# State-space stage: segment sums as differences of running sums, one diagonal product for both directions

## What was changed

The running sums of the decays (which the projection already computes for its tables) are kept in PSUM and split into two fp32r parts each; so is the logarithm of dt less the running sum. These numbers form a table of 64 columns for each tile. In the state-space stage the table is turned on TensorE, two tiles at a time, and put into a left and a right factor with rows of ones. A segment sum, with the logarithm of dt in it, is then one fp32r product over 32 rows with a right factor that ScalarE spreads over the heads, on top of an fp32r product of the identity with a bar that holds -1e30 outside the triangle. The two directions have a PSUM tile each; after the exponent VectorE adds them and multiplies the sum by C times B straight from PSUM, so that one diagonal product serves both directions and takes x as it is. The skip product and the output's last sum go from VectorE to GpSimd. The loops of this stage are written out, the first tile of each sequence leaves out the carried part and the last tile the forward state, and the merge of the attention's tables moves to tiles 1 and 2. In the first expert alone the tokens of the next are turned after the third chunk instead of the first.

```diff
@@ stage_project @@
+            act.wait_ge(pre, 10 + LOG_TERMS)
+            act.activation(w3[:], w2[:], ACT.Ln).then_inc(pre_exp, 1)
...
+        dve.tensor_scalar(w2[:], dt[:], TINY, None, ALU.max).then_inc(pre, 1)
+        dve.wait_ge(pre_exp, 5)
...
+        run = [ps[:, BANKS, 2 * NT * HEADS:3 * NT * HEADS], ps[:, BANKS + 1, 0:NT * HEADS]]
+        run = [of.rearrange("p (a t h) -> p a t h", a=NT // 2, h=HEADS) for of in run]
+        less = [w4[:, :, HEADS * d:HEADS * d + HEADS].rearrange("p (a t) h -> p a t h", t=2) for d in range(2)]
+        log = [w3[:, :, HEADS * d:HEADS * d + HEADS].rearrange("p (a t) h -> p a t h", t=2) for d in range(2)]
+        to = run_table(res)
+        for d in range(2):
+            dve.tensor_copy(to[:, :, :, d, 0, :].bitcast(F32R), run[d]).then_inc(run_step, 1)
+            dve.tensor_tensor(less[d], log[d], run[d], ALU.subtract).then_inc(run_step, 1)
+        for d in range(2):
+            dve.wait_ge(run_step, 2 * d + 2)
+            dve.tensor_tensor(to[:, :, :, d, 1, :].bitcast(F32R), run[d], to[:, :, :, d, 0, :], ALU.subtract).then_inc(run_step, 1)
+            dve.tensor_copy(to[:, :, :, d, 2, :].bitcast(F32R), less[d]).then_inc(run_step, 1)
+        for d in range(2):
+            dve.wait_ge(run_step, 2 * d + 6)
+            dve.tensor_tensor(to[:, :, :, d, 3, :].bitcast(F32R), less[d], to[:, :, :, d, 2, :], ALU.subtract).then_inc(run_step, 1)
+        dve.wait_ge(run_step, 10)
@@ stage_ssd, TensorE @@
-    def segments(t, s):
-        pe.wait_ge(rf_ready, t + 1)
-        pe.wait_ge(rb_ready, t + 1)
-        pe.wait_ge(e_ready, t + 1)
-        for half in range(2):
-            hs = slice(GH * half, GH * half + GH)
-            pe.matmul(seg[:, hs, :], tri[:, GT, :], rf[s][:, hs, :], start=True, stop=False)
-            mm = pe.matmul(seg[:, hs, :], tri[:, LT, :], rb[s][:, hs, :], start=False, stop=True)
-        mm.then_inc(seg_mm, 1)
...
+    def products(t):
+        s = t % 2
+        after(pe, w_ready, GROUPS * t)
+        for g in range(GROUPS):
+            mm = pe.matmul(cb[:, g, :], xb[s][:, SSM_W // P + g, :], xb[s][:, SSM_W // P + GROUPS + g, :],
+                           start=True, stop=True)
+        mm.then_inc(cb_mm, 1)
+        after(pe, stb_ready, t)
+        for g in range(GROUPS):
+            mm = pe.transpose(psb[:, g, :], xb[s][:, SSM_W // P + g, :], ident[:])
+        mm.then_inc(btok_mm, 1)
+    def segments(t, g):
+        q = GROUPS * t + g
+        if g == 0:
+            pe.wait_ge(spread_ready, HEADS * t + HEADS)
+        for d in range(2):
+            after(pe, e_ready, 2 * (q - 1) + d + 1)
+            at = slice(P // 2 * (t % 2) + P // 4 * d, P // 2 * (t % 2) + P // 4 * d + P // 4)
+            pe.matmul(seg[d][:], identr[:], bar[d][:], start=True, stop=False)
+            pe.matmul(seg[d][:], left[at, t // 2, :], spread[at, group(g), :], start=False, stop=True).then_inc(seg_mm, 1)
+    def body(t):
+        s = t % 2
+        if t + 1 < NT:
+            to_tokens(t + 1)
+        if not opens(t):
+            pe.wait_ge(sf_ready, carries(t - 1))
+            after(pe, off_scaled, offs(t - 1))
+            for g in range(GROUPS):
+                mm = pe.matmul(pso[:, group(g), :], xb[s][:, SSM_W // P + GROUPS + g, :], Sf[:, group(g), :], start=True, stop=True)
+            mm.then_inc(off_mm, 1)
+        pe.wait_ge(btok_ready, t + 1)
+        pe.wait_ge(xst_ready, 2 * t + 2)
+        if not closes(t):
+            after(pe, sf_ready, carries(t - 1))
+            for g in range(GROUPS):
+                mm = pe.matmul(psf[:, group(g), :], btok[s][:, g, :], xst[s][:, 0, group(g), :], start=True, stop=True)
+            mm.then_inc(sf_mm, 1)
+        after(pe, stb_ready, t)
+        for g in range(GROUPS):
+            mm = pe.matmul(pss[:, group(g), :], btok[s][:, g, :], xst[s][:, 1, group(g), :], start=True, stop=True)
+        mm.then_inc(sb_mm, 1)
+        if t + 1 < NT:
+            segments(t + 1, 0)
+        pe.wait_ge(xtok_ready, t + 1)
+        after(pe, yo_ready, t)
+        for g in range(GROUPS):
+            pe.wait_ge(w_ready, GROUPS * t + g + 1)
+            for h in range(GH * g, GH * g + GH):
+                mm = pe.matmul(psy[:, h, :], W[s][:, h, :], xtok[s][:, h, :], start=True, stop=True)
+        mm.then_inc(y_mm, 1)
+        if t + 1 < NT:
+            products(t + 1)
+            segments(t + 1, 1)
...
+    for k in range(NT // 2):
+        to, at = (pso, 0) if k == 0 else (psy, k - 1) if k < 5 else (psf, 0)
+        mm = pe.transpose(to[:].rearrange("p h e -> p (h e)")[:, P * at:P * at + P], runs[:, k, :], ident[:])
+        if k in (0, NT // 2 - 1):
+            mm.then_inc(turn_mm, 1)
+    to_tokens(0)
+    pe.wait_ge(ident_ready, 1)
+    pe.wait_ge(bars, 2)
+    pe.wait_ge(sides, 2)
+    segments(0, 0)
+    products(0)
+    segments(0, 1)
+    pe.wait_ge(sides, 6)
+    for t in range(NT):
@@ stage_ssd, ScalarE @@
-    def scaled(t, s):
-        act.wait_ge(y_mm, t + 1)
-        for d in range(2):
-            for h in range(HEADS):
-                mul = act.mul(xdt[s][:, d, h, :], psx[:, HD * h:HD * h + HD], dt[:, bass.ds(t, 1), HEADS * d + h])
-        mul.then_inc(xd_ready, 1)
-    def exponent(t, s):
-        act.wait_ge(seg_mm, 2 + t + 1)
-        act.wait_ge(w_ready, 2 * t + 2)
-        act.activation(E[s][:].rearrange("p g h l -> p (g h) l"), seg[:], ACT.Exp).then_inc(e_ready, 1)
...
+    def exponents(t, g):
+        q = GROUPS * t + g
+        after(act, w_ready, q - 1)
+        for d in range(2):
+            act.wait_ge(seg_mm, 2 * q + d + 1)
+            act.activation(E[q % 2][:, d], seg[d][:], ACT.Exp).then_inc(e_ready, 1)
+    def spreads(t):
+        of = rows(t)
+        after(act, seg_mm, 4 * (t - 2) + 4)
+        for h in range(HEADS):
+            act.mul(spread[of, h, :], right[of, t // 2, :], picks[of, h:h + 1]).then_inc(spread_ready, 1)
+    def body(t):
+        exponents(t, 1)
+        if t + 1 < NT:
+            tokens(t + 1)
+        act.wait_ge(sb_mm, t + 1)
+        act.copy(stb[:, t, :, :], pss[:]).then_inc(stb_ready, 1)
+        if t + 1 < NT:
+            exponents(t + 1, 0)
+            states(t + 1)
+        if t + 2 < NT:
+            spreads(t + 2)
+        if t == MERGE[0]:
+            for i in range(2):
+                act.wait_ge(merge_step, 2 + i)
+                act.activation(ex2[i], ex2[i], ACT.Exp).then_inc(merge_exp, 1)
...
@@ stage_ssd, GpSimd @@
+    def weighted(t):
+        s = t % 2
+        pool.wait_ge(xtok_ready, t + 1)
+        after(pool, sb_mm, t - 1)
+        for d in range(2):
+            pool.tensor_tensor(xst[s][:, d], xtok[s][:], over(wdt[:, d, t, :]), ALU.mult).then_inc(xst_ready, 1)
+    def skipped(t):
+        s = t % 2
+        after(pool, y_out, t - 1)
+        pool.tensor_tensor(xskip[s][:], xtok[s][:], over(dsk[:]), ALU.mult).then_inc(skip_ready, 1)
+    def out(t):
+        pool.wait_ge(yo_ready, t + 1)
+        pool.wait_ge(skip_ready, t + 1)
+        pool.tensor_tensor(res["y"][:, t, :].rearrange("p (h e) -> p h e", e=HD), yo[t % 2][:], xskip[t % 2][:], ALU.add).then_inc(y_out, 1)
+    for d, of in ((0, LE), (1, GE)):
+        pool.tensor_scalar(bar[d][:], tri[:, of:of + 1, :].broadcast_to([P, GH, P]), -1.0, -NEG, ALU.add, ALU.mult).then_inc(bars, 1)
+    weighted(0)
+    pool.wait_ge(comb_out, 16 * COMB)
+    for t in range(NT):
+        if t + 1 < NT:
+            weighted(t + 1)
+        skipped(t)
+        out(t)
@@ stage_ssd, VectorE @@
-        for d in range(2):
-            dve.tensor_tensor(W[s][:, d].rearrange("p (g r) l -> p g r l", g=GROUPS), E[s][:],
-                              cb[s][:, d].unsqueeze(2).broadcast_to([P, GROUPS, GH, P]), ALU.mult).then_inc(w_ready, 1)
...
+    def side(ks, of):
+        for to, by, plus in ((left, ones_c, sums_c), (right, sums_c, ones_c)):
+            dve.tensor_scalar(to[:, ks, :].rearrange("p k s -> p (k s)"), of, by, plus, ALU.mult, ALU.add).then_inc(sides, 1)
+    def weights(t, g):
+        q = GROUPS * t + g
+        e = E[q % 2]
+        dve.wait_ge(e_ready, 2 * q + 2)
+        dve.tensor_tensor(e[:, 0], e[:, 0], e[:, 1], ALU.add).then_inc(both_ready, 1)
+        dve.wait_ge(both_ready, q + 1)
+        dve.wait_ge(cb_mm, t + 1)
+        after(dve, y_mm, t - 1)
+        dve.tensor_tensor(W[t % 2][:, group(g), :], e[:, 0], cb[:, g:g + 1, :].broadcast_to([P, GH, P]), ALU.mult).then_inc(w_ready, 1)
+    def body(t):
+        s = t % 2
+        if not opens(t):
+            dve.wait_ge(off_mm, offs(t))
+            after(dve, y_out, t - 1)
+            dve.tensor_tensor(yo[s][:], pso[:], over(ex[:, FROM_START, t, :]), ALU.mult).then_inc(off_scaled, 1)
+            if not closes(t):
+                dve.tensor_tensor(Sf[:], Sf[:], over(ex[:, ALL_F, t, :]), ALU.mult).then_inc(sf_scaled, 1)
+        weights(t, 1)
+        if not closes(t):
+            dve.wait_ge(sf_mm, carries(t))
+            if opens(t):
+                dve.tensor_copy(Sf[:], psf[:]).then_inc(sf_ready, 1)
+            else:
```

(195 more changed lines are left out.)

83 lines of the change are left out of this document (10 added, 73 removed).

## The program it belongs to

```python
a_cs = jnp.cumsum(dtc * A.reshape(g, r), axis=2)
xdt = xc * dtc[..., None]
diff = a_cs[:, :, :, None] - a_cs[:, :, None, :]
Lm = jnp.exp(jnp.where(tri, diff, -jnp.inf))
cb = jnp.einsum('bclgn,bcsgn->bclsg', Cc, Bc)
y_diag = jnp.einsum('bclsgr,bcsgrp->bclgrp', cb[..., None] * Lm, xdt)
decay_to_end = jnp.exp(a_cs[:, :, -1:] - a_cs)
states = jnp.einsum('bclgn,bclgr,bclgrp->bcgrpn', Bc, decay_to_end, xdt)
# scan over chunks: prev * exp(a_cs[-1]) + states
y_off = jnp.einsum('bclgn,bcgrpn,bclgr->bclgrp', Cc, prev_states, jnp.exp(a_cs))

y_f = ssd_scan(xh, dt_f, A[0], Bg, Cg)
y_b = rev(ssd_scan(rev(xh), rev(dt_b), A[1], rev(Bg), rev(Cg)))
y = y_f + y_b + d_skip[:, None] * xh
```

## Where the time went without the edit

| what | us |
|---|---|
| median of 3 runs (lowest, highest) | 3495.39 (3494.06, 3496.69) |
| the profiled execution, its own time | 3490.89 |
| its span in the profile | 3489.1 |
| PE busy in the span | 3369.8 |
| DVE busy | 2344.5 |
| ACT busy | 1898.4 |
| POOL busy | 432.2 |

### Profiler output for the unedited kernel

How to read it: one execution, slowest core, us unless ns; L and a number is a source line. 1 busy time by engine, 2 the same in 40 slices (tenths; PEclk the granted TensorE clock), 3 DMA queues, 4 the chain that set the end, 5 groups by cost and what they waited for, 6 DMA issues and landing times.

```text
span 3489.1 us, 60146 instructions
## 1 busy us (share of the span) xinstructions
PE 3369.8 (97%) x20362; PEld 3091.4 (89%) x20362; DVE 2344.5 (67%) x3853; ACT 1898.4 (54%) x3331; POOL 432.2 (12%) x410
## 2 busy tenths in 40 slices
PE   8999989899959999999999999999999999999997
PEld 6889889678849999898999989899998989999996
DVE  5522167897677677676767767676776767676687
ACT  4222167443336556565656656565665656566576
POOL 0011056443210000000000000000000000000013
PEclk9999989999979999999999999999999999999999
DMA  4234254234347777777777777777777777777786
GB/s 160 93 103 161 87 120 118 67 123 168 124 173 231 242 234 237 235 237 240 234 243 234 237 236 236 238 236 242 236 238 237 235 237 234 246 234 228 236 287 233
DMA packets 247665, 712.43 MB, mean 204 GB/s; under 512 B 53601, under 2 KB 68897, under 8 KB 247233
## 3 DMA queue, kind: packets, MB, share of 16 engines
q1 hardware_dynamic: 230400, 650.54, 58.1%
q0 software_dynamic: 17088, 59.53, 6.0%
HBM read 648.00 MB, written 61.96 MB: 203 GB/s over the span
## 4 chain that ended last, share of the span: by engine, by line
PE 70%; DVE 1%; DMA 0%; POOL 0%; issue 0%; POOLq 0%; ACT 0%; DVEq 0%
PE moe_gu L2050 32%; PE moe_gu L2051 14%; PE moe_dns L2062 5%; PE moe_dns L2064 5%; PE moe_dnp L2065 5%; PE moe_dnp L2066 5%; PE moe_dns L2063 5%; PE moe_dns L2038 0%; PE moe_dns L2039 0%; DMA moe_xg_p<-tmp_h,moe_grow_p 0%; DVE rtr_found L2405 0%; DVE rtr_affT L2407 0%; DVE rtr_found L2403 0%; POOL moe_rstd L2023 0%; POOL moe_xg_s L1950 0%
## 5 line engine op out<-in xcount | busy, mean ns | idle before, releaser
L2050 PE MATMUL moe_gu<-moe_xgT,moe_whi 128*128 128x384 f32 x5632 | 1619.2, 361 | 1.2 <-DVE moe_xgT L2279 1.2
L2257 DVE TENSOR_TENSOR moe_wlo<-moe_raw,moe_whi 128x1024 fp32r<-128x1024 f32 x1056 | 1291.8, 1224 | 459.1 <-ACT moe_whi L2149 454.3
L2051 PE MATMUL moe_gu<-moe_xgT,moe_wlo 128*128 128x192 f32 x5632 | 1408.2, 250 | 0.0
L2149 ACT CAST moe_whi<-moe_raw 128x1024 fp32r<-128x1024 f32 x1056 | 1105.6, 1047 | 386.3 <-PE moe_dnp L2066 380.3
L2051 PEld LDWEIGHTS moe_gu<-moe_xgT,moe_wlo 128*128 128x128 f32 x5632 | 1075.7, 191 | 0.6
L2050 PEld LDWEIGHTS moe_gu<-moe_xgT,moe_whi 128*128 128x128 f32 x5632 | 1057.3, 188 | 2.1 <-DVE moe_xgT L2279 1.4
L1959 POOL DMA_INDIRECT tmp_acc<-moe_og_s,moe_srow_s x15 | 24.3, 1617 | 2074.0 <-ACT moe_og_s L2182 1936.1
L2062 PE MATMUL moe_dns<-moe_whi,moe_hid 128*128 128x512 f32 x704 | 275.9, 392 | 0.0
L2065 PE MATMUL moe_dnp<-moe_whi,moe_hid 128*128 128x512 f32 x704 | 275.6, 392 | 0.0
L2064 PE MATMUL moe_dns<-moe_wlo,moe_hid 128*128 128x512 f32 x704 | 275.6, 391 | 0.0
L2066 PE MATMUL moe_dnp<-moe_wlo,moe_hid 128*128 128x512 f32 x704 | 275.5, 391 | 0.0
(11 more groups left out here) (319 smaller groups left out, 4391.5 us busy)
## 6 DMA issues: line engine op xcount, KB each, us to landing
moe_raw<-in_w_ffn SPq DMA_DIRECT2D x1056, 512.0 KB, 4.1
res_early<-in_w_in SPq DMA_DIRECT2D x10, 1024.0 KB, 5.4
tmp_qkT<-prj_share POOLq DMA_DIRECT2D x24, 256.0 KB, 2.6
res_early<-tmp_qkT SPq DMA_DIRECT2D x16, 384.0 KB, 6.8
res_early<-tmp_xbc SPq DMA_DIRECT2D x12, 512.0 KB, 3.8
res_early<-in_x SPq DMA_DIRECT2D x12, 512.0 KB, 5.8
tmp_h<-res_early SPq DMA_DIRECT2D x12, 512.0 KB, 2.6
tmp_acc<-res_early SPq DMA_DIRECT2D x12, 512.0 KB, 4.1
```

The costliest lines, as they stand in the source:

```text
L2050: pe.matmul(out[:, a, 0:2 * CAP], whi[c][:, j, :], x, start=(j == 0), stop=False)
L2051: mm = pe.matmul(out[:, a, 0:CAP], wlo[c][:, j, :], x[:, 0:CAP], start=False, stop=(j == KD - 1))
L2149: act.copy(whi[c][:], raw[c][:]).then_inc(hi_done, 1)
L2257: dve.tensor_tensor(wlo[c][:], raw[c][:], whi[c][:].bitcast(F32), ALU.subtract).then_inc(lo_done, 1)
```

## Forecast, written ahead of the run

PE and DVE fill the state-space stage; tiles fall to 8.5 us, saving 32 us; about 4 us of prologue is added, most of a 2.39 us wait removed: net about 31 us, 3464 us, range 3450 to 3480.

## Measured

Change in run time: -1.1%.

| kernel | median us (lowest, highest) | ratio to before, 95% interval |
|---|---|---|
| before, beside the changed kernel | 3496.03 (3494.06, 3496.69) | |
| changed | 3457.83 (3456.82, 3462.09) | 0.9894 [0.9877, 0.9911] |

The account below looks back on a forecast made before the run.

Parts of the forecast that it names:

- Its frame: State-space stage: twelve tiles of about 11.2 us, none hidden; PE busy 44.00 and DVE 44.31 of 46 us.
- twelve equal tiles of 11.2 us: State-space stage: each tile goes from about 11.2 to 8.5 us, 12 x 2.7 = 32 us saved.
- the segment products: State-space stage, PE: from 4.4 us a tile to 1.9 us, eight fp32r products starting 0.235 us apart.
- the waits: State-space stage: chain PE, exponent, sum, product, PE crosses engines; 8.5 us a tile though no engine needs more than about 7.
- The prologue: Before the stage's first tile: the table, its turning and the first spreads add about 4 us.
- The wait for the first expert's gather: First expert: the later token turn removes most of the 2.39 us in which PE waits for its gather.
- The logarithm and the table in the projection: Projection: both should hide under its matmuls.
- The way to the other side: State-space stage: ACT sets the pace at 12 us a tile, prologue adds 6 us; 3509 us; slower had chance 0.03.

## Review

### Why the prediction was right, and where its sum was not

The forecast was 3464 us, 31 us less than before; measured were 3457.83 us, 38.2 us less. Its frame held: the state-space stage lies open on the time, two engines fill it, and the change relieves both.

**The main cause of the gain.** From the first diagonal product to the last the stage takes 95.0 instead of 127.8 us, 32.8 us less, because PE lost half of its diagonal products (45.4 to 24.1 us) and, in the same change, DVE's busy time fell from about 10.8 to 5.2 us a tile (44.31 of 46 us at 11.24 us a tile, 14.75 of 25 us at 8.85 us). Either alone brings much less. In the changed kernel with its diagonal products made twice, the stage takes 115.9 us and the kernel 3485.1 us, with PE busy throughout and 10.65 us a tile. In the kernel before with half its diagonal products, the stage takes 118.0 us and the kernel 3486.5 us, with DVE 96% busy over it (114.73 of 120 us). So one relief takes 11.9 or 9.8 us off the stage, and both take 32.8 us; in the time of the whole kernel, 3493.4 us before and 3457.8 us changed, it is 8 or 7 us and 36 us.

**A part that the forecast had no term for.** It counted twelve equal tiles of 11.2 us. One step, from the fourth tile to the fifth, took 16.4 us before, because PE waited 3.88 us for DVE to clear the carried state between the sequences and then ran at a mean granted clock of 0.57 for 4 us; the others took 11.1 us. Now it takes 8.0 us, and the others 8.75 us. So about 5.3 of the 32.8 us are this gap, and the rest is the shorter tile. The gap is also gone with the diagonal products made twice, and still there in the kernel before with half of them; which piece of the change closed it (the loops written out, the clearing left out, the merge moved) no run separates.

**The step that failed: the segment products.** The forecast took them from 4.4 to 1.9 us a tile, with the 0.235 us that the fp32r products of the mixing stage need each. They take 0.425 us each here, 3.4 us for the eight of a tile. Nor were they 4.4 us before: that was busy time, in which neighbouring records overlap, and from start to start the four fp32 products took 3.4 us as well (eight records 0.43 us apart). So the change to fp32r saved PE nothing. The cause is that products over 128 rows alternate with products over 32 rows. With all of them over 128 rows, and the exponent taken at scale 0 since the sums are then wrong, they start 0.235 us apart and the kernel takes 3443.7 us; with the exponent at scale 0 and the rows as changed it takes 3460.7 us. With the two 128-row products before the two 32-row ones, the sums unchanged, the kernel takes 3446.5 us and a group of four 1.17 instead of 1.79 us: about 0.38 us for the two changes that are gone, and about 0.24 us because the two 32-row products, on different rows, run together. The Trainium skill states a cost of changing in "TensorEngine Tiling (Array Packing)", section "Key Properties": "Changing tiling mode (not just tile) drains the TensorE". These runs agree, at about 0.19 us for each change (0.425 less 0.235 us).

**What cancelled it: the waits.** Because a chain of exponent, sum and product crosses the engines, the forecast put 1.5 us of waits on top of 7 us of work and came to 8.5 us a tile. There are no such waits: PE is busy in 25.00 of 25.00 us, at 8.85 us a tile in steady state. The exponents of one group are taken while PE works on the state products. From the first tile's diagonal products to the last tile's (642.6 to 735.3 us) a tile takes 8.4 us on average, less than 8.85 us because the tiles at the ends of the sequences leave out products. So the forecast met the number by luck: two errors of about 1.5 us a tile had opposite signs, and the gap between the sequences lay unnoticed in its 11.2 us.

**The prologue** was to cost 4 us. From the first product of the stage to the first diagonal product it took 18.4 us (624.2 to 642.6) against 16.7 us (626.7 to 643.4) before, so 1.7 us. The wait for the first expert's gather, 2.39 us, is gone, but in the profiled pair this expert is only 0.7 us shorter (104.6 instead of 105.3 us), since its first 4 us ran at the lower clock after the change and at the full one before. In two other traces of the changed kernel's form that began the experts at the full clock (the reordered segment products, and the exponent at scale 0) the experts took 2466.2 us in all, 2.6 us less than the 2468.8 us before, as expected of the wait. The logarithm and the table in the projection show no cost: TensorE's first product of the attention output starts at 455.5 us instead of 456.5 us. Added up, 32.8 less 1.7 plus 2.4 us make about 34 us; the interval of the measured ratio reaches from 31 to 43 us, and the rest is not explained.

**DVE's load before** was not only its own work. The two weight products of a tile took up to 4.89 us beside GpSimd's products, while a product of the same size takes 1.21 us when GpSimd is idle. The Trainium skill, "SBUF — State Buffer", section "SBUF: two separate sides", describes an exclusive lock on a shared port pair between a VectorE operation with two SBUF inputs and a GpSimd operation that reads SBUF; the trace agrees, with both inputs of the weight product in SBUF. In the changed kernel the weight product reads C times B from PSUM, starts while a GpSimd operation runs in nearly every tile, and takes 686 to 689 ns for 512 elements in all 24 cases. The sum of the exponents has both inputs in SBUF and is not stretched either (681 to 693 ns): where a GpSimd operation overlaps it, it starts 0.16 to 0.6 us before that one, and it is GpSimd's output sum that takes 1656 ns instead of 1260 ns. Without the stretching the weight products and the backward source before would have taken about 43.6 us (24 and 12 operations of 1.21 us) instead of 66.5 us, so about 23 of the 33.5 us that these operations lost on DVE are an end of stretching and not fewer elements; this is an estimate. It is hardly that GpSimd has less to do: it is busy about 4.7 us a tile after (13.41 of 25 us) and 5.0 us before (20.63 of 46 us). Whether the input in PSUM or the order of starts is worth more no run separates.

**The way to the other side**, ScalarE as the pacemaker at 12 us a tile, did not come: it is busy in 17.17 of 25.00 us.

### What to carry to other kernels

When two engines are both above 90% in a stage, neither relief can be judged alone: here each of them took 10 to 12 us off the stage and both 33 us, 7 or 8 us and 36 us in the whole kernel. A price taken from another stage holds only for the same neighbours: before a product over fewer rows is put between full ones, count the changes of row size, and group products of one size together. Before a mean time of a tile is taken as what each tile costs, look for the one step that is longer than the others; here it was 16.4 us among steps of 11.1 us. After a change, read the busy share in a steady stretch; PE at 25.00 of 25.00 us said at once that the next gain lay in PE's own products, and a mere reordering of them brought another 11 us.

### What was not expected of the hardware

- A change between products over 128 and over 32 rows costs about 0.19 us: 0.425 us from start to start in place of 0.235 us, for 512 columns in fp32r.
- Two products over different groups of 32 rows, issued one after the other, share one stretch of 0.49 us.
- DVE products with both inputs in SBUF ran up to 2.4 times longer beside GpSimd (1212 to 2912 ns for one size in one trace). Where DVE's operation started first (24 sums of 681 to 693 ns) it kept its time, and GpSimd's took 1656 instead of 1260 ns.
